# The order of a round's row fetches on GpSimd: four u, four v, four u, four v in place of eight u, eight v

**Trace summary.** One profiled execution on the slowest core, in us unless ns is written; L12 is line 12 of the kernel. 1 busy time (PEld: TensorE's weight loads), 2 busy tenths in 40 slices (PEclk: granted clock), 3 DMA queues, 4 the chain that ended last, 5 costly groups with the idle time before them and its releaser, 6 DMA issues.

```text
span 1615.1 us, 18050 instructions
## 1 busy us (share of the span) xinstructions
PE 1096.4 (68%) x5265; PEld 611.2 (38%) x5265; DVE 1060.4 (66%) x2633; ACT 753.7 (47%) x2538; POOL 1029.0 (64%) x1030
## 2 busy tenths in 40 slices
PE   7986777786876577765667668786667746444445
PEld 7974454353453144422233335343225313111111
DVE  2658978665675895865575688675557596767442
ACT  2224446454436453365543643535543747444442
POOL 0006766766666775667765777567776777777772
PEclk9999898887898799977787789888889878667778
DMA  9878999999999999999999999999999999999997
GB/s 346 317 327 315 409 411 412 410 412 409 412 411 410 409 407 411 414 409 409 409 413 412 408 391 410 412 412 409 409 411 391 392 409 409 409 410 409 410 409 280
DMA packets 163299, 641.50 MB, mean 397 GB/s; under 512 B 18522, under 2 KB 18818, under 8 KB 151170
## 3 DMA queue, kind: packets, MB, share of 16 engines
q0 software_dynamic: 147456, 536.94, 83.6%
q1 hardware_dynamic: 15746, 103.43, 15.8%
HBM read 639.24 MB, written 1.05 MB: 396 GB/s over the span
## 4 chain that ended last, share of the span: by engine, by line
DMA 33%; PE 24%; POOL 22%; issue 9%; DVE 7%; ACT 4%; POOLq 0%; ACTq 0%; DVEq 0%; PEldq 0%
DMA v_ring<-in_v,idx_all 28%; PE acc L1617 11%; POOL u_ring L473 9%; POOL v_ring L473 9%; PE bank L1355 4%; DMA u_ring<-in_u,idx_all 4%; PE bank L1359 3%; DVE u_ring L967 2%; PE bank L1333 2%; POOL w_ring L473 2%; POOL arena L473 2%; PE bank L1567 2%; DMA arena<-in_v,idx_all 1%; ACT ez L1235 1%; ACT diag L1243 1%
## 5 line engine op out<-in xcount | busy, mean ns | idle before, releaser
L1617 PE MATMUL acc<-v_ring,diag 128*64 128x512 f32 x1536 | 462.1, 751 | 293.7 <-DMA v_ring<-in_v,idx_all 202.5
L473 POOL DMA_INDIRECT u_ring<-in_u,idx_all x448 | 457.5, 1021 | 278.6 <-issue 134.5
L473 POOL DMA_INDIRECT v_ring<-in_v,idx_all x448 | 449.4, 1003 | 239.0 <-PE acc L1617 121.3
L967 DVE SCALAR_TENSOR_TENSOR u_ring<-u_ring,xrep 128x1024 f32<-128x1024 f32 x336 | 397.7, 1225 | 274.1 <-DMA u_ring<-in_u,idx_all 269.2
L1617 PEld LDWEIGHTS acc<-v_ring,diag 128*64 128x64 f32 x1536 | 134.0, 169 | 598.2 <-issue 329.0
L1026 ACT ACTIVATE arena<-bank 128x512 f32<-128x512 f32 (+1 forms) x58 | 31.0, 552 | 366.5 <-PE bank L1355 185.9
L1238 ACT ACTIVATE act_w<-ez,gz 128x1 f32<-128x1 f32 x512 | 170.3, 380 | 8.5
L1235 ACT ACTIVATE ez<-zz,z 128x1 f32<-128x1 f32 x512 | 170.3, 379 | 8.6
L1230 ACT ACTIVATE zz<-z 128x2 f32<-128x2 f32 x256 | 49.9, 195 | 177.0 <-DVE u_ring L967 121.4
L1617 PE MATMUL acc<-arena,xrep 128*64 128x512 f32 x256 | 74.7, 739 | 82.2 <-DMA arena<-in_v,idx_all 78.2
L1617 PE MATMUL acc<-v_ring,xrep 128*64 128x512 f32 x256 | 72.6, 715 | 79.8 <-DMA v_ring<-in_v,idx_all 79.5
(11 more groups left out here) (179 smaller groups left out, 1395.2 us busy)
## 6 DMA issues: line engine op xcount, KB each, us to landing
w_ring<-in_wall SPq DMA_DIRECT2D x80, 1024.0 KB, 8.4
u_ring<-in_u,idx_all POOLq DMA_INDIRECT x448, 14.3
v_ring<-in_v,idx_all POOLq DMA_INDIRECT x448, 14.2
kept<-in_wall SPq DMA_DIRECT2D x6, 1024.0 KB, 12.7
u_ring<-in_wall SPq DMA_DIRECT2D x4, 1024.0 KB, 10.0
arena<-in_wall SPq DMA_DIRECT2D x3, 1024.0 KB, 10.7
h<-in_x SPq DMA_DIRECT2D x2, 512.0 KB, 8.6
xrep<-in_gains SPq DMA_DIRECT2D x2, 512.0 KB, 14.2
```

The lines of the kernel that those rows point to most:

```text
L473: nc.gpsimd.indirect_dma_start(out=ring[:, r, :], out_offset=None, in_=table, in_offset=bass.IndirectOffsetOnAxis(ap=idx_all[:, at:at + 1] ...
L967: ins = V.scalar_tensor_tensor(out=ring[:, r, :], in0=ring[:, r, :], scalar=1.0, in1=token_rows(first + n)[r % PACK], op0=ALU.mult, op1=AL ...
L1617: ins = M(acc[half(r % PACK), s], diagonal((first + n) * RING + r), ring[:, r, s], start=False, stop=last and q + PACK == RING)
```

**Timings so far.**

| what | us |
|---|---|
| median of 3 runs | 1617.62 (1617.32 to 1619.14) |
| profiled execution, its time | 1616.86 |
| its span | 1615.1 |
| PE / DVE / ACT / POOL busy | 1096.4 / 1060.4 / 753.7 / 1029.0 |

**Task.**

```python
D_MODEL = 1024; SEQ = 256; DEPTH = 2
PEER_HEADS = 8; PEER_TOPK = 16; N_EXPERTS = 128 * 128; PEER_CHUNK = 128

def peer(h, norm_g, w_q, sub_keys, u, v):
    ...
    experts = (e1 * N_KEYS + e2).reshape(T, PEER_HEADS * PEER_TOPK)
    gates = jax.nn.softmax(cs, axis=-1).reshape(T, PEER_HEADS * PEER_TOPK)
    def chunk(args):
        xc, ec, gc = args
        uc = jnp.take(u, ec, axis=0)
        z = jnp.einsum('td,ted->te', xc, uc).astype(jnp.float32)
        act = jax.nn.gelu(z) * gc
        vc = jnp.take(v, ec, axis=0)
        return jnp.einsum('te,ted->td', act.astype(vc.dtype), vc)
    ...

def reference(x, ...):
    for layer in range(DEPTH):
        h = h + (hgrn2_mixer(...) if layer < 1 else dilated_attention(...))
        h = h + peer(h, ffn_norm[layer], peer_w_q[layer], peer_sub_keys[layer], peer_u[layer], peer_v[layer])
    return h
```

**Change tried.** GpSimd's program for rounds 1 to 47 asks for u rows 0 to 3, v rows 0 to 3, u rows 4 to 7, v rows 4 to 7. Before, it asked for u rows 0 to 7, then v rows 0 to 7. Round 0 and the last phase (rounds 48 to 63) keep their order, the waits of each row stay the same, and the other engines' programs are unchanged.

```diff
             u_rows(0)
             v_rows(0)
             for n in range(1, LAST):
-                u_rows(n)
-                v_rows(n)
+                for of in (range(HELD // 2), range(HELD // 2, HELD)):
+                    u_rows(n, of)
+                    v_rows(n, of)
             u_rows(LAST)
```

**Forecast.** The prediction took memory traffic as the bound, unchanged by the reordering; the queue would cover longer waits, and of 5.2 us lacking in thin stretches perhaps half a microsecond would be gained: 1617.2 us, range 1612 to 1624.

**After the run.** The edit cost 0.88% of the run time.

The changed kernel took 1632.94 us (median of 4 runs, 1628.67 to 1634.63), the kernel before 1617.9 us: a ratio of 1.0088, interval 1.0068 to 1.0108, so 15 us slower. The profiled execution is the shortest of the four (1628.67 us, span 1626.9 us).

What follows compares the result with a forecast made beforehand.

Steps and rivals of the forecast that it cites:

- The bound: Whole kernel: memory traffic bounds it, 405 to 416 GB/s in nearly every stretch from about 140 to 1600 us.
- a wait of 13.5 us is still covered by a queue of 14.3 us: GpSimd's waits for TensorE before v rows: longest 8.4 us, may grow by up to 5.1 us; almost none reaches the DMA engines.
- eleven rows: GpSimd's queue: a fetch lands 14.3 us after issue, at 1.28 us a row, so about eleven rows stand in it.
- The stretch that the prediction took as a sign of a deep queue: At 840 us: GpSimd issued only 6 rows, and the core still moved 415 GB/s.
- the thin stretches: At 960 and from 1220 to 1280 us, 377 to 389 GB/s: they lack 5.2 us, which could be won.
- the pause inside the round takes up what is late: Between rounds, VectorE's routing and TensorE's projections have four rows' time, not eight; the pause between bursts makes up the delay.
- The waits for VectorE, forecast to shrink: GpSimd's waits for VectorE, 19.0 us before the change, were to shrink; no size given.
- the strongest way to a slower kernel: Where weights and projections meet, TensorE falls 5 us further behind; four places lose 3 us each, 1630 us; slower: chance 0.23.

**Why the prediction was wrong.**

The prediction said no change (1617.2 us, 1612 to 1624); the change made the kernel 15 us slower, 1632.94 against 1617.9 us.

**Main cause.** Requests for four u rows and four v rows in turn ("four and four") leave too few rows in GpSimd's queue ahead of the DMA engines, so that time which GpSimd loses reaches them; eight and eight, the order before, hides it. The same short pauses put into GpSimd's program, 43 us in all, cost the kernel before 1.0 us (1618.56 us, against 1617.6 us without them beside it) and the changed kernel 34 us (1666.66 against 1632.94 us). The time that is lost without any pauses is of two kinds: waits for ring slots, which the order makes longer, and fetches held up by VectorE's products. With VectorE's product of a u row and the token replaced by a plain sum of the u row, which reads one SBUF input and leaves the mean fetch at 0.96 us, the order cost 3.1 us (1617.05 against 1613.93 us): the longer waits alone are a small part, and 12 of the 15 us come only where both meet.

**The bound was right.** The kernel is bound by its memory traffic, the traffic is unchanged, and the loss shows as holes in it: of 35 slices of the profile, from the fifth to the 39th of 40 equal parts of the span, ten lie under 405 GB/s, worth 21 us, where the kernel before has three, worth 5.5 us.

**The step that failed: "a wait of 13.5 us is still covered by a queue of 14.3 us".** The longest wait for TensorE came out at 15.9 us, near the forecast. But 14.3 us from issue to landing is no cover of 14.3 us. It is a median over all places (4.1 to 29.0 us in the kernel before), and it holds a fetch's own flight, the time that it takes with nothing ahead of it. In the stretch from 540 to 600 us, where VectorE is busy for 53 of the 60 us in the kernel before, the u fetches of the kernel before land after (shortest, median, longest):

```profile
DMA to landing us min/median/max: 8.0/11.5/15.2
```

and those of the kernel after:

```profile
DMA to landing us min/median/max: 5.5/6.3/9.5
```

The lower row is a queue at its floor: holes stand in this stretch (370 GB/s), so about 5.5 us is taken as flight. By these rows the cover is the landing time less some 5.5 us (an estimate): 6 us here before the change, under 1 us after it; and not eleven rows stand ahead at 14.3 us but at most about seven (8.8 us at 1.28 us a row, an estimate). The stretch that the prediction took as a sign of a deep queue, 840 to 860 us with six rows issued and 415 GB/s, moved 4.22 of its 8.31 MB for SyncE's weights.

**A drained queue fills up slowly; this the prediction left out.** A fetch takes GpSimd 0.94 us and 0.30 us pass to the next, 1.24 us for a row that the DMA engines move in 1.28 us (an estimate at 410 GB/s). Where only rows move, a row wins back 0.04 us. The last phase of the kernel before, where GpSimd hardly waits, shows it: u fetches land after (shortest, median, longest), from 1300 to 1340 us and from 1540 to 1580 us,

```profile
DMA to landing us min/median/max: 8.3/11.2/13.9
```

```profile
DMA to landing us min/median/max: 15.2/18.7/23.2
```

7.5 us won in 240 us, the time of some 188 rows. In the changed kernel the queue stays at its floor from 760 to 820 us (5.9, 6.5 and 7.2 us), where rows alone move at 410 GB/s, and is deep again only from 820 to 880 us (9.8, 19.9 and 23.0 us), where SyncE's weights share the DMA engines (8.18 of 24.79 MB).

So between the weight transfers a drained queue stays short, and what GpSimd loses there shows. In the kernel before the waits were 62 short ones (longest 8.4 us), and the queue came to its floor in few places, the thin stretches (from 1240 to 1280 us, at 383 and 385 GB/s, u fetches landed after 6.4 us in the median); when GpSimd is paused there, it waits less for TensorE (121.3 us in all fell to 64.4).

**The second step that failed: "the pause inside the round takes up what is late".** The prediction held that VectorE and TensorE would make up their delay between the two halves of a round. Each engine works in program order, and VectorE's step between rounds stands after the eighth u row. That row now comes four rows later. At 440 us TensorE waited 8.26 us for that step, then did its projection, and GpSimd waited 15.87 us for the v rows behind it: a hole of 322 GB/s. The waits for VectorE, forecast to shrink, grew from 19.0 to 32.9 us. And where VectorE works off what is late, its products run without gaps and hold up GpSimd: its fetches lost about 96 us in place of 66. For this the prediction had no term.

**What was forecast as the strongest way to a slower kernel came nearest**: the longest waits drain the queue, four places lose 3 us each, 1630 us. It was given part of the chance of 0.23. Its waits and its drained queue are what the traces show, but that its time is near 1632.94 us is in part luck: ten slices lost about 2 us each, and without the fetches that VectorE's products hold up, which it did not count, the order cost 3.1 us.

What stays open: why the queue is shorter, and how much each chain between the engines makes of it. The order changed in rounds 0 to 5 of each phase alone cost 6 us and lengthened GpSimd's waits for VectorE; changed in rounds 6 to 15 alone it cost 12 us and lengthened those for TensorE. The distance between u and v rows has its part (two u rows and two v rows in turn: 1683.16 us at a distance of 2 rows, 1648.74 at 6, 1663.5 at 10), and so have the bursts (four and four at 12 rows: 1647.92 us). The landing time followed the length of the bursts (14.3 us with eight rows, 9.7 with four, 7.7 or 7.8 with two), but no run took these apart chain by chain.

**What to carry to other kernels.**

A kernel that keeps its DMA engines full is not safe from a reordering that moves no byte: ask how many requests stand ahead, place by place, less the flight time of one, and how fast the issuing engine can fill them up again. If it issues hardly faster than the DMA engines move (here 1.24 against 1.28 us a row), a drained queue stays short until other transfers slow the rows down. That one long wait then costs more than many short ones of the same sum fits these traces, but no run tested it alone. A pause of known length in the issuing engine measures the cover directly: a kernel that hides it has some, one that shows most of it has little.

**What the runs showed of the hardware that was not expected.**

GpSimd's indirect fetch takes 0.94 us beside VectorE's products whose second input lies in PSUM (last phase, mean 939 ns) and up to 2.00 us beside products with both inputs in SBUF, each 1.22 us long. What it takes there depends on when it starts. In the changed kernel's trace 112 fetches start 0.04 to 1.0 us after such a product began, and every one of them ends 2.02 to 2.04 us after the product began, so that the earliest take 2.00 us and the latest little over 1 us; 16 fetches start within the first 0.04 us, and they take 0.94 us. Beside products with a token in PSUM 160 fetches take 0.93 to 0.95 us, wherever they start.

With one input in SBUF the mean fell from 1.04 and 1.05 us to 0.96 us in the changed order. The Trainium skill, page "SBUF — State Buffer", section "Who interferes with whom", says that a VectorE instruction with two SBUF inputs contends with a GpSimd instruction that reads SBUF; the traces agree, with an extra 1.03 us for a fetch that takes its row numbers from SBUF. The same section of the Trainium skill reports that a probe did not show `tensor_tensor` stalling a DMA. Here the operation is `scalar_tensor_tensor` and the DMA an indirect one; its issue is slowed, and for this case the measurement decides. That the product also writes its row back and the sum does not was not tried apart; but the products with a token in PSUM write it too, and the fetches beside them stay at 0.94 us.
